# First modulation's weights in places of their own, all issued at once; parameters in two parts; the context's norm later

### What does this kernel compute?

```python
def rmsnorm(x, w):
    xf = x.astype(F32)
    y = xf * lax.rsqrt(jnp.mean(xf * xf, axis=-1, keepdims=True) + EPS)
    return (y * w.astype(F32)).astype(x.dtype)

def adaln(cond, w, b):
    m = (jax.nn.silu(cond) @ w + b)[:, None, :]
    return jnp.split(m, 6, axis=-1)

def modulate(h, shift, scale):
    return h * (1 + scale) + shift

def first_block(...):
...
        mod = adaln(c, w_ada[i], b_ada[i])
        mod_c = adaln(c_ctx[None, :], w_ada[i], b_ada[i])
        hc = modulate(rmsnorm(ctx, norm1_w[i]), mod_c[0], mod_c[1])
...
            pc = hc @ w_in[i][:, :COL_Z]
...
        h = modulate(rmsnorm(x, norm1_w[i]), mod[0], mod[1])
        mix, _, _ = token_mixer(h @ w_in[i], rows, GRID_W, h_f, h_b, a, lp)
        x = x + mod[2] * mix
...
    return rmsnorm(x, final_norm_w)
```

### Which lines change?

- The sixteen steps of `w_ada` of the first eight modulation products no longer go through the ring of four places. Each has a place of its own (`FIRST_SLOTS`) and a semaphore of its own, and SyncE issues all of them right behind the tokens `x`. `w_in` has the ring to itself from the beginning, and its first steps are issued behind them, with the context's tokens behind its first two.
- The parameters' loads are parted. Those of the first tile (`c`, `c_ctx`, `b_ada`, the norms' weights and a few more, 10 loads) stay on ScalarE's queue; the other 42 go to SyncE's, three ahead of each `w_ada` step from the third. TensorE turns the first tile first and the other six ahead of modulation products 6 and 7.
- ScalarE makes the silu of `c` and `c_ctx` before the tokens' squares. The context's squares, roots and scaling come behind the first unit's split, and its eight blocks are made at units 3, 5, 7, 9, 11, 13, 14 and 15 instead of at the gates (units 0, 2, ..., 14).
- In the modulation of the tokens, ScalarE writes the whole result of blocks 4 to 7 as well, which VectorE did, and the split of the second unit's weights comes behind block 3 on both engines.

```diff
-    PRODUCTS = 4
+    PRODUCTS, SCALED_BY_VECTOR = 4, 4
+    FIRST_SLOTS = (24, 26, 28, 30, 64, 66, 68, 70, 58, 60, 62, 50, 52, 54, 84, 86)
...
-        self.squares = flat(arena.f(self.LOW_AT, 2))
+        self.squares = flat(arena.f(self.PROD_AT + 1, 2))
+        self.first_steps = [flat(arena.f(n, 2)).rearrange("p (k n) -> p k n", k=4) for n in self.FIRST_SLOTS]
...
+        self.first_params = [load for load in core.par.loads if load[0] == 0]
+        self.later_params = [load for load in core.par.loads if load[0]]
...
-        units = [("ada", n, adas[n]) for n in range(self.FIRST_ADA)]
+        units = []
...
+        two_mixers = [(kind, n) for kind, n, j in units[0:2 * DB]]
+        self.context_of = {two_mixers[u]: k for k, u in enumerate((3, 5, 7, 9, 11, 13, 14, 15))}
...
+        later = iter(self.later_params)
+        for n, step in enumerate(self.first_steps):
+            if n == 2:
+                sp.wait_ge(self.zeroed, 1)
+            for tile, row, count, col, ap in islice(later, 3 if n >= 2 else 0):
+                sp.dma_start(self.raw[row:row + count, tile, col:col + ap.shape[1]], ap).then_inc(self.later_params_in, 16)
+            half, i = n % 2, n // 2
+            src = self.w_ada.rearrange("(k p) n -> p k n", p=P)[:, 4 * half:4 * half + 4, i * 256:(i + 1) * 256]
+            sp.dma_start(step, src).then_inc(self.first_landed[n], 16)
+        assert next(later, None) is None
         flow.load(sp, [j for kind, n, j in self.units[0:2]])
         sp.dma_start(self.tokens[:, 4:6, :], self.ctx_in.rearrange("(b p) d -> p b d", p=P)).then_inc(self.context_in, 16)
         flow.load(sp, [j for kind, n, j in self.units[2:]])
...
-        pe.wait_ge(self.params_in, 16 * len(core.par.loads))
-        for k in range(tiles):
+        def turn_tokens():
+            for k in range(DB):
+                bank = to_bank()
+                for b in range(4):
+                    ins = pe.transpose(bank[:, b * P:(b + 1) * P], self.tokens[:, b, k * P:(k + 1) * P], core.ident[:])
+                ins.then_inc(self.turned, 1)
+
+        pe.wait_ge(self.params_in, 16 * len(self.first_params))
+        pe.transpose(to_bank()[:, 0:P], self.raw[:, 0, :], core.ident[:]).then_inc(self.turned, 1)
+        pe.wait_ge(self.x_in, 16)
+        turn_tokens()
+        pe.wait_ge(self.cond_ready, 1)
+        for i in range(4):
+            self.first_modulation(pe, i)
+        pe.wait_ge(self.scaled, 4)
+        turn_tokens()
+        for i in range(4, self.FIRST_ADA - 2):
+            self.first_modulation(pe, i)
+        pe.wait_ge(self.later_params_in, 16 * len(self.later_params))
+        for k in range(1, tiles):
             pe.transpose(to_bank()[:, 0:P], self.raw[:, k, :], core.ident[:]).then_inc(self.turned, 1)
-        pe.wait_ge(self.x_in, 16)
-        for k in range(DB):
-            bank = to_bank()
-            for b in range(4):
-                ins = pe.transpose(bank[:, b * P:(b + 1) * P], self.tokens[:, b, k * P:(k + 1) * P], core.ident[:])
-            ins.then_inc(self.turned, 1)
-        pe.wait_ge(self.cond_ready, 1)
-        for kind, i, j in units[0:4]:
-            self.modulation(pe, i, j)
-        for k in range(DB):
-            pe.wait_ge(self.scaled, 4)
-            bank = to_bank()
-            for b in range(4):
-                ins = pe.transpose(bank[:, b * P:(b + 1) * P], self.tokens[:, b, k * P:(k + 1) * P], core.ident[:])
-            ins.then_inc(self.turned, 1)
-        for kind, i, j in units[4:self.FIRST_ADA]:
-            self.modulation(pe, i, j)
+        for i in range(self.FIRST_ADA - 2, self.FIRST_ADA):
+            self.first_modulation(pe, i)
         self.columns(pe, self.FIRST_ADA - 1)
         pe.wait_ge(self.taken, tiles + 2 * DB)
-        pe.wait_ge(self.scaled, 6)
-        context = 0
-        for kind, i, j in units[self.FIRST_ADA:]:
+        for kind, i, j in units:
...
-            if kind == "gate":
-                k, context = context, context + 1
+            if (kind, i) in self.context_of:
+                k = self.context_of[kind, i]
+                if k == 0:
+                    pe.wait_ge(self.scaled, 6)
                 if k >= 2:
                     pe.wait_ge(self.context_whole, k - 1)
...
+    def first_modulation(self, pe, i):
+
+        if i >= 2:
+            pe.wait_ge(self.mod_out, i - 1)
+        for part in range(2):
+            pe.wait_ge(self.first_landed[2 * i + part], 16)
+            w = self.first_steps[2 * i + part]
+            for k in range(4):
+                rows = slice(64 * (k % 2), 64 * (k % 2) + 64)
+                ins = pe.matmul(self.half(i)[rows, :], self.cond[:, 4 * part + k, :], w[:, k, :], start=part == 0 and k < 2, stop=part == 1 and k >= 2)
+        ins.then_inc(self.first_done, 1)
+        if i:
+            self.columns(pe, i - 1)
...
-        for tile, row, n, col, ap in par.loads:
+        for tile, row, n, col, ap in self.first_params:
             act.dma_start(self.raw[row:row + n, tile, col:col + ap.shape[1]], ap).then_inc(self.params_in, 16)
         act.wait_ge(self.constants, 4)
...
-        def square(b):
-            if order.n:
-                order.wait(order.n)
-            order.tick(act.activation(self.squares, self.tokens[:, b, :], ACT.Square, accum_out=self.ss[:, b:b + 1]))
-
-        act.wait_ge(self.x_in, 16)
-        for b in range(4):
-            square(b)
+        def squares(lo, hi):
+            for b in range(lo, hi):
+                if order.n:
+                    order.wait(order.n)
+                order.tick(act.activation(self.squares, self.tokens[:, b, :], ACT.Square, accum_out=self.ss[:, b:b + 1]))
+            order.wait(order.n)
+            act.activation(self.rms[:, lo:hi], self.ss[:, lo:hi], ACT.Sqrt, scale=1.0 / D, bias=core.eps[:]).then_inc(self.rms_ready, 1)
+
         act.wait_ge(self.taken, 1)
         act.wait_ge(self.cond_zeroed, 1)
         act.activation(self.cond[:, :, 0], column(core, "c", 0, DB), ACT.Silu).then_inc(self.cond_zeroed, 1)
         act.activation(self.cond[:, :, 1], column(core, "c_ctx", 0, DB), ACT.Silu).then_inc(self.cond_ready, 1)
-        act.wait_ge(self.context_in, 16)
-        for b in (4, 5):
-            square(b)
-        order.wait(order.n)
-        act.activation(self.rms, self.ss, ACT.Sqrt, scale=1.0 / D, bias=core.eps[:]).then_inc(self.rms_ready, 1)
-        for kind, i, j in units[0:self.FIRST_ADA]:
-            self.keep_modulation(act, i, j)
+        act.wait_ge(self.x_in, 16)
+        squares(0, 4)
+        for i in range(self.FIRST_ADA):
+            self.keep_modulation(act, i)
         flow.split_high(act, 0)
         act.wait_ge(self.mod_ready, 1)
         for k in range(DB):
             act.activation(self.high[:, k, :], self.normed[:, k, :], ACT.Identity, scale=self.scale[:, k, 0:1], bias=core.mod[:, k, 0:1]).then_inc(self.rounded, 1)
-        flow.split_high(act, 1)
-        context, taps, before = 0, 0, None
-        for kind, i, j in units[self.FIRST_ADA:]:
+            if k >= self.SCALED_BY_VECTOR:
+                act.activation(self.normed[:, k, :], self.normed[:, k, :], ACT.Identity, scale=self.scale[:, k, 0:1], bias=core.mod[:, k, 0:1]).then_inc(self.whole, 1)
+            if k == self.SCALED_BY_VECTOR - 1:
+                flow.split_high(act, 1)
+        taps = 0
+        for kind, i, j in units:
             if kind == "ada":
                 self.keep_modulation(act, i, j)
                 continue
             flow.split_high(act, j.split0 + 2)
+            if j is units[0][2]:
+                act.wait_ge(self.context_in, 16)
+                squares(4, 6)
...
-        for k in range(tiles):
-            dve.wait_ge(self.turned, k + 1)
-            dve.tensor_copy(core.columns[:, k * P:(k + 1) * P], self.banks[k % 5][:, 0:P]).then_inc(self.taken, 1)
-        dve.wait_ge(self.taken, tiles)
+        dve.wait_ge(self.turned, 1)
+        dve.tensor_copy(core.columns[:, 0:P], self.banks[0][:, 0:P]).then_inc(self.taken, 1)
         for k in range(DB):
-            m = tiles + k
+            m = 1 + k
             dve.wait_ge(self.turned, m + 1)
             dve.tensor_copy(core.resid[:, k, :], self.banks[m % 5][:, :]).then_inc(self.taken, 1)
         dve.wait_ge(self.rms_ready, 1)
-        order.then(dve.reciprocal(self.rstd, self.rms))
-        dve.wait_ge(self.taken, tiles + DB)
-        for b in range(6):
+        order.then(dve.reciprocal(self.rstd[:, 0:4], self.rms[:, 0:4]))
+        dve.wait_ge(self.taken, 1 + DB)
+        for b in range(4):
             dve.tensor_scalar(self.tokens[:, b, :], self.tokens[:, b, :], self.rstd[:, b:b + 1], None, ALU.mult).then_inc(self.scaled, 1)
         for k in range(DB):
-            m = tiles + DB + k
+            m = 1 + DB + k
             dve.wait_ge(self.turned, m + 1)
             dve.tensor_copy(self.normed[:, k, :], self.banks[m % 5][:, :]).then_inc(self.taken, 1)
+        for k in range(1, tiles):
+            m = 2 * DB + k
+            dve.wait_ge(self.turned, m + 1)
```

(37 more changed lines are left out.)

### Where does the old version spend its time?

The page is one execution under the profiler, slowest core; times in us unless marked ns, Lnnn a source line. Parts: engine busy times, 40 slices in busy tenths (PEclk is TensorE's granted clock), DMA queues, the critical chain, the costliest instruction groups (busy, mean ns, idle before and its releaser), DMA issues. The chain is left out here.

```text
span 4107.9 us, 48749 instructions
## 1 busy us (share of the span) xinstructions
PE 3841.0 (94%) x18759; PEld 3124.4 (76%) x18759; DVE 2171.4 (53%) x2860; ACT 1506.5 (37%) x2382; POOL 412.6 (10%) x354
## 2 busy tenths in 40 slices
PE   7999888889999999999988889999999999977999
PEld 5788655667788878887778867888888887866887
DVE  4998444556543454445844555344344644355653
ACT  4564444444332332222622223223343323244322
POOL 2672122210000000001221200000000000000000
PEclk9999899999999999999998989999999999988999
DMA  5334532323333333333300023333222333400332
GB/s 170 86 123 131 166 100 94 105 74 91 89 90 96 97 93 98 95 99 88 105 14 0 0 77 102 95 95 94 92 82 78 97 98 88 137 18 10 93 97 87
DMA packets 588884, 364.06 MB, mean 89 GB/s; under 512 B 16647, under 2 KB 570455, under 8 KB 588199
## 3 DMA queue, kind: packets, MB, share of 16 engines
q1 hardware_dynamic: 583136, 349.67, 28.6%
q10 hardware_dynamic: 5575, 11.97, 0.8%
HBM read 345.70 MB, written 15.89 MB: 88 GB/s over the span
## 5 line engine op out<-in xcount | busy, mean ns | idle before, releaser
L1144 PE MATMUL later_bank<-arena 128*128 128x512 f32 (+1 forms) x6792 | 1449.4, 375 | 31.8 <-DVE arena L1117 27.2
L1144 PEld LDWEIGHTS later_bank<-arena 128*128 128x128 f32 x6792 | 1204.9, 190 | 271.8 <-DVE arena L1117 40.3
L1144 PE MATMUL middle_bank<-arena 128*128 128x512 f32 x4944 | 1141.8, 392 | 24.9 <-DVE arena L2596 9.9
L1109 ACT ACTIVATE arena<-arena 128x1024 fp32r<-128x1024 f32 (+2 forms) x526 | 545.2, 1037 | 1594.1 <-PE later_bank L1144 769.8
L1144 PEld LDWEIGHTS middle_bank<-arena 128*128 128x128 f32 x4944 | 927.2, 188 | 241.3 <-DVE arena L1117 26.6
L1117 DVE TENSOR_TENSOR arena<-arena 128x1024 fp32r<-128x1024 f32 (+2 forms) x526 | 639.5, 1216 | 568.9 <-ACT arena L1109 568.0
L1144 PE MATMUL front_bank<-arena 128*128 128x512 f32 (+3 forms) x1776 | 353.5, 360 | 14.0 <-DVE arena L1117 10.4
L1144 PEld LDWEIGHTS front_bank<-arena 128*128 128x128 f32 (+1 forms) x1776 | 295.9, 190 | 67.2 <-DVE arena L1117 12.9
L1292 POOL TENSOR_TENSOR arena<-arena 128x512 f32<-128x512 f32 x120 | 178.1, 1484 | 154.3 <-ACT arena L1497 137.6
L1626 DVE SCALAR_TENSOR_TENSOR arena<-arena,columns 128x512 f32<-128x512 f32 x120 | 131.6, 1152 | 4.3 <-DVE arena L1569 0.8
L1603 DVE SCALAR_TENSOR_TENSOR arena<-front_bank,columns,arena 128x510 f32<-128x510 f32 (+1 forms) x224 | 126.4, 625 | 4.0 <-ACT arena L1433 3.2
(11 more groups left out here) (486 smaller groups left out, 3741.5 us busy)
## 6 DMA issues: line engine op xcount, KB each, us to landing
arena<-in_w_in SPq DMA_DIRECT2D x90, 512.0 KB, 3.8
arena<-in_ffn_w_gate SPq DMA_DIRECT2D x76, 512.0 KB, 3.7
arena<-in_ffn_w_up SPq DMA_DIRECT2D x76, 512.0 KB, 3.7
arena<-in_w_mlp SPq DMA_DIRECT2D x64, 512.0 KB, 3.9
arena<-in_w_ada SPq DMA_DIRECT2D x48, 512.0 KB, 5.3
arena<-in_ffn_w_down SPq DMA_DIRECT2D x48, 512.0 KB, 3.7
ssd_cum_rows<-scratch_cum SPq DMA_DIRECT2D x64, 256.0 KB, 6.0
arena<-in_gm_w_in SPq DMA_DIRECT2D x32, 512.0 KB, 3.8
```

The costliest lines, as they stand in the source:

```text
L1109: act.activation(self.high[q % self.AHEAD][:, 0:kb * cols], self.raw[g % RING][:, 0:kb * cols], ACT.Copy).then_inc(self.high_done, 1)
L1144: ins = pe.matmul(out, still, moving, start=first and n_pass == 0, stop=last and n_pass == 2)
```

### How fast was the old version?

| | |
|---|---|
| time, median of 3 runs | 4117.29 us (4116.6 to 4123.46) |
| the profiled execution's own time | 4109.66 us |
| its span | 4107.9 us |
| mean granted TensorE clock | 0.963 of full speed |
| TensorE matmuls busy | 3841.0 us (94%) |
| VectorE busy | 2171.4 us (53%) |
| ScalarE busy | 1506.5 us (37%) |
| GpSimd busy | 412.6 us (10%) |
| first TensorE instruction starts | 20.98 us |
| first product with `w_in` starts | 57.61 us |

### What was expected?

The bound was taken to be the way to the first product with w_in: TensorE's late start and waits for w_ada. 13.3 - 1.2 + 0.5 = 12.6 us saved gave 4104.7 us, range 4099 to 4110.5 us.

### What happened to the run time?

About level: a run takes 0.35% less time than it did.

| | before | after |
|---|---|---|
| time, median of 12 runs | 4118.48 us (4109.65 to 4126.47) | 4103.77 us (4099.34 to 4110.89) |
| ratio, 95% interval | | 0.9965 [0.9956, 0.9975] |
| the profiled execution's own time | 4109.66 us | 4110.70 us |
| its span | 4107.9 us | 4109.0 us |
| mean granted clock | 0.963 | 0.960 |

The account below looks back on a forecast made before the run.

Parts of the forecast that it names:

- The start: TensorE's first instruction, needing only the early parameters and the tokens (6.1 us of load): estimated at 9.5 us, before 20.98 us.
- TensorE's own work: From TensorE's first instruction to the complete modulation: turnings, parameter tiles, eight modulation products and last columns, 30.8 us together.
- The modulation complete: End of the first modulation products, before the first product with w_in: near 41.3 us instead of 54.62 us, 13.3 us earlier.
- The transfers: Loads of tokens and sixteen w_ada steps: 10.5 MB take 31 us, and the last steps are needed at about 35 us.
- The context's blocks: Blocks moved from gates to later units, one more in the full convolution stretch on VectorE: about 1.2 us lost.
- The shared modulation of the tokens: Modulation of the tokens, behind the complete modulation products: perhaps 0.5 us given back.
- Nothing later changes: The program behind the stretches counted in the sum: no change in time.
- The feared way to a slower kernel: VectorE holds each of twelve later gate and value units 2 us longer: 24 us lost, 4128 us; slower by over 0.2%: 0.03.

### Why was the prediction right?

The main cause of the outcome (4103.77 us against 4118.48 us, 14.7 us less; forecast 4104.7 us) is that TensorE begins 10.4 us earlier, at 10.55 instead of 20.98 us, and then runs to the complete modulation without a wait: 30.1 us with 0.01 us of gaps, where the kernel before takes 33.6 us with 3.2 us of gaps, or 36.4 us in another execution. The early start is shown by a run: with all the parameters' loads together again and the rest of the change kept, TensorE began at 23.81 us, 13.3 us later than in the trace of the whole change from the same group of runs, and the kernel took 4116.08 us, 13.4 us more than the whole change (4102.72 us) and 0.9996 [0.9985, 1.0007] of before.

What the weights' own places are worth by themselves is not separated. With the weights back in the ring of four places and the early parameters kept, TensorE began at 10.4 to 10.6 us but had the modulation at 53 to 54 us, and the kernel took 4114.12 us, or 4116.61 us with the later parameters spread between the steps; neither is clear of the time before. In both, the later parameters stood on the same queue as the steps that refill the ring, and the clock was at half for 13.7 us. The kernel before, whose ring had nothing in its way, waited 2.8 us for `w_ada`. From its 33.6 to 36.4 us and a start at 10.55 us I estimate a complete modulation at 44.2 to 46.9 us for early parameters over such a ring, against 40.1 to 40.7 us with the change; no run shows it.

- **The start, forecast at 9.5 us:** 10.55 us. The term was sized from the tokens' 2.1 MB alone. They landed 8.0 us after their issue at 0.82 us, so earlier than the estimate; what ended last was the last of the ten first parameters, issued at 5.35 us behind the stream.
- **TensorE's own work, forecast at 30.8 us and 1 us for ScalarE's squares:** 30.1 us, and no wait for the squares. TensorE's first turning of the tokens took 6.18 us and not 5.01 us. Its transposes follow one another by 0.21 us at first, as at half clock, and by 0.11 us later; before the change seven turned parameter tiles stood ahead of it and took part of the slow stretch.
- **The modulation complete, forecast at 41.3 us:** 40.68 and 40.09 us. The saving of 13.3 us is 13.9 us between the first pair of traces and 17.4 us between the second. The step that was mis-sized is what the waits for `w_ada` cost: I took them as idle time, and in the second trace of the kernel before 6.8 us at half clock followed them. The Trainium skill, in "TensorE: Matmul & The Clock Gate", section "Part 1: The HAM clock gate", says that "the default state is throttled, and activity releases the throttle"; the traces agree, with sixteen matmuls of the modulation at 3.60 us behind the waits and at 1.95 us later in the same execution.
- **The transfers, forecast to be out of the way (31 us of load, last steps needed at 35 us):** right in its outcome, with the load 3 us longer than estimated. The last of the sixteen steps had landed at 34.7 us, and the product that needs it began at 37.55 us without a wait; the queues then moved 341 GB/s, by that time for what comes behind.
- **The context's blocks, forecast to cost 1.2 us:** mis-sized. From the complete modulation to the first context product the kernel before needs 115.8 and 118.3 us in two traces, the change 119.3 to 120.3 us in five, so 1.0 to 4.5 us, although the stretch also holds what the shared modulation gives back. With the blocks at units 2, 4, 5, 6, 8, 10, 12 and 14 that stretch is 116.35 us, and the kernel takes 4095.78 us instead of 4102.72 us. So the placement alone costs about 3 us of this stretch and 6.9 us of the time; 4.3 and 5.8 us of that lie in the first stage by the traces, and the rest is not located. One block is two instructions of VectorE, 0.53 and 0.82 us; I had counted this work for the one additional block, not that the last two blocks stand directly before the first product that needs them (1.1 us of wait for that, gone with the earlier places). Which part of the remaining difference comes from how VectorE and GpSimd meet was not separated.
- **The shared modulation of the tokens, forecast to give back 0.5 us:** 0.4 us at the first unit, 0.8 us at the second. From the complete modulation to ScalarE's first instruction released by the first unit it is 11.87 us (40.68 to 52.55) instead of 12.25 us (54.62 to 66.87); to the end of the second unit's matmuls it is 17.3 instead of 18.1 us.
- **Nothing later changes:** not quite. The rest of the first stage, from the first context product on, took 292.5 and 293.0 us before and 292.6 to 297.4 us in the six traces with the change or a part of it. I have no cause for it that a run shows.

That the sum was near the measured difference is in part luck. Two errors worked against each other: the saving was 0.6 us larger than forecast in one pair of traces and 4.1 us in the other, and what was given back behind it was larger too. At the end of the first stage the two traces of the change are 6.1 to 13.5 us ahead of the two of the kernel before, 9.8 us on average, while the medians differ by 14.7 us. Where the other 5 us arise is not shown. The feared way to a slower kernel, VectorE holding each of the twelve later units 2 us longer, did not come: its hold on TensorE rose from 10.4 us (13.4 us in the second trace) to 16.2 us (14.5 us).

### What carries over to other kernels?

Where a prologue is a chain of one engine's own work behind two supplies, removing one supply's wait can be worth nothing while the other stands: with the early parameters undone the time went back by 13.4 of the 16.4 us that the whole change gained in the same group of runs, although the weights stood ready. Load the few small parameters that the first instruction needs by themselves and first. Keep what is needed later out of the queue that refills a ring, or give weights that are used once places of their own when memory is free at that moment; with the ring and those loads on one queue, the kernel was at 4114.12 and 4116.61 us. Work that is moved behind a bottleneck should go to units where the other engine still has room, and not next to its own consumer.

### What did the runs show of the hardware?

- **Short waits of TensorE can cost twice.** With the ring and the parameters spread, waits of 0.6 to 1.7 us before single weight steps were followed by 10.2 us at half clock, with eight matmuls at 1.98 instead of 1.08 us. In the kernel before, waits of 2.8 and 2.7 us in all for the same steps stand in two traces, and 6.8 us at half clock followed in one of them.
- **TensorE's first turning of the tokens begins at half clock though the profile's granted clock reads 1.00 there.** In the kernel after, VectorE's copies of the turned blocks, four transposes each, follow one another by 0.85 us until 15.3 us, and the 32 transposes take 6.18 us, against 3.69 us for the same number later. The trace's first record of the clock stands at 15.95 us, 5.4 us behind the first matmul. Read such a start by the distances between instructions.
- **A small load behind a large stream lands late.** With all the parameters together, TensorE was released by the last of them 1.4 us after its issue ended in the kernel before, where 27 GB/s were under way, and 4.1 us after it with 380 GB/s, most of it on the other queue. With the whole change it was 4.9 us. The Trainium skill, in "DMA: Bandwidth & Descriptors", section "Queues, rings and completion order", has both queues served in turn by the same 16 engines, packet by packet. The trace agrees as far as it goes: between 19.7 and 23.2 us, 254 packets of the small loads' queue lie mixed with 1253 of the other.
- **Two executions of one kernel differ by 12 us without any change.** Of the 12.0 us between the spans of the two traces before, 5.8 us lie in the first stage and 5.0 us in the second; of the 8.5 us between the two after, 7.2 us lie in the second. Over all eight traces the second stage takes 428 to 436 us with 74 to 93 us at half clock, and the three longest have the most of it. A pair of traces can therefore hide or double a difference of this size; the stages' ends and the medians of many runs told it.
